# Placing the preceding sequence's steps behind the fourth product of a page pair, not the third

### Which function is being tuned?

```python
def key_inv_rms(rows, w_uk):
    kn = jnp.einsum('...kl,lhd->...khd', rows[..., :KV_LORA], w_uk)
    ss = jnp.sum(kn * kn, -1) + jnp.sum(rows[..., KV_LORA:] ** 2, -1)[..., None]
    return lax.rsqrt(ss / QK_DIM + EPS)

def mla_attend(q_eff, rows, r, mask, w_uk, w_uv):
    q_lat = jnp.einsum('...qhd,lhd->...qhl', q_eff[..., :NOPE_DIM], w_uk)
    s = (jnp.einsum('...qhl,...kl->...hqk', q_lat, rows[..., :KV_LORA])
         + jnp.einsum('...qhd,...kd->...hqk', q_eff[..., NOPE_DIM:], rows[..., KV_LORA:]))
    s = s * jnp.swapaxes(r, -1, -2)[..., :, None, :]
    p = jax.nn.softmax(jnp.where(mask, s, -jnp.inf), axis=-1)
    o_lat = jnp.einsum('...hqk,...kl->...qhl', p, rows[..., :KV_LORA])
    return jnp.einsum('...qhl,lhd->...qhd', o_lat, w_uv)
```

### What does the change do?

On TensorE and on VectorE the even steps of the preceding sequence, and the scores of the new tokens in page pair 3, stand behind product `n = 3` of their page pair and not behind `n = 2`. On VectorE the adds of product 3 are therefore done ahead of the step. ScalarE, GpSimd and the transfers have the same programs as before.

```diff
@@ TensorE, pairs(s, u, before, after) @@
                     for n in range(7):
                         for g in range(2):
                             product(s, q, n, g)
-                        if n == 2:
+                        if n == 3:
                             if before and 2 * q < STEPS:
                                 step(s - 1, 1 - u, 2 * q)
                             if 2 * q == STEPS:
@@ VectorE, pairs(s, u, before, after) @@
                     adds(s, q, 2)
+                    adds(s, q, 3)
                     if before and 2 * q < STEPS:
                         step(s - 1, 1 - u, 2 * q)
                     if 2 * q == STEPS:
                         new_scored(s, u)
-                    for n in range(3, 7):
+                    for n in range(4, 7):
                         adds(s, q, n)
```

### What did one profiled run look like?

How to read it: one execution, slowest core, us unless ns; L and a number is a source line. 1 busy time by engine, 2 the same in 40 slices (tenths; PEclk the granted TensorE clock), 3 DMA queues, 4 the chain that set the end, 5 groups by cost and what they waited for, 6 DMA issues and landing times. The chain is left out here.

```text
span 2346.0 us, 39399 instructions
## 1 busy us (share of the span) xinstructions
PE 2227.6 (95%) x13958; PEld 1903.7 (81%) x13958; DVE 1351.2 (58%) x2193; ACT 1111.9 (47%) x2840; POOL 1077.8 (46%) x712
## 2 busy tenths in 40 slices
PE   6999999999999999899999986999999999999799
PEld 5999889889898988689997764777777777777599
DVE  4766676767676767652125657556555565655510
ACT  4455545454545455443344545554444454544322
POOL 5555656565656565266660006333333333333165
PEclk8999999999999999899999987999999999999899
DMA  4564646464646465334442312212202112021544
GB/s 157 202 216 159 233 159 233 159 232 159 230 162 232 160 232 179 122 126 156 154 160 94 112 53 91 62 31 62 71 22 68 30 58 71 21 71 52 203 157 136
DMA packets 80349, 309.83 MB, mean 132 GB/s; under 512 B 14578, under 2 KB 21874, under 8 KB 54690
## 3 DMA queue, kind: packets, MB, share of 16 engines
q1 hardware_dynamic: 80162, 307.38, 38.9%
HBM read 279.56 MB, written 27.79 MB: 131 GB/s over the span
## 5 line engine op out<-in xcount | busy, mean ns | idle before, releaser
L703 POOL TENSOR_TENSOR w_lo<-raw,w_hi 128x1024 fp32r<-128x1024 f32 x218 | 540.1, 2498 | 370.3 <-ACT w_hi L915 370.2
L122 PE MATMUL bank<-h_hi,w_hi 128*128 128x304 f32 x1776 | 552.3, 311 | 17.3 <-DVE h_lo L334 6.2
L124 PE MATMUL bank<-h_hi,w_lo 128*128 128x304 f32 x1776 | 538.7, 303 | 0.0
L123 PE MATMUL bank<-h_lo,w_hi 128*128 128x304 f32 x1776 | 536.5, 302 | 0.0
L122 PE MATMUL bank<-b_hi,a_hi 128*128 128x512 f32 x896 | 362.9, 405 | 20.8 <-POOL a_lo L2447 8.3
L915 ACT ACTIVATE w_hi<-raw 128x1024 fp32r<-128x1024 f32 x216 | 216.6, 1050 | 344.4 <-PE bank L124 344.4
L122 PEld LDWEIGHTS bank<-h_hi,w_hi 128*128 128x128 f32 x1776 | 336.0, 189 | 32.8 <-DVE h_lo L334 8.1
L123 PE MATMUL bank<-b_lo,a_hi 128*128 128x512 f32 x896 | 356.0, 397 | 0.0
L124 PE MATMUL bank<-b_hi,a_lo 128*128 128x512 f32 x896 | 355.4, 397 | 0.0
L123 PEld LDWEIGHTS bank<-h_lo,w_hi 128*128 128x128 f32 x1776 | 337.1, 190 | 2.3 <-issue 1.7
L124 PEld LDWEIGHTS bank<-h_hi,w_lo 128*128 128x128 f32 x1776 | 336.5, 189 | 0.0
(11 more groups left out here) (384 smaller groups left out, 3947.8 us busy)
## 6 DMA issues: line engine op xcount, KB each, us to landing
raw<-in_a_units SPq DMA_DIRECT2D x112, 1024.0 KB, 5.0
raw<-in_b_in_units SPq DMA_DIRECT2D x20, 1024.0 KB, 4.9
past<-in_cache SPq DMA_DIRECT2D x64, 288.0 KB, 3.4
pt<-in_cache_t SPq DMA_DIRECT2D x64, 256.0 KB, 2.6
raw<-in_o_units SPq DMA_DIRECT2D x16, 1024.0 KB, 5.2
s_in<-in_state_in SPq DMA_DIRECT2D x31, 512.0 KB, 7.0
out_state_out<-s_in SPq DMA_DIRECT2D x31, 512.0 KB, 6.8
s_t<-in_state_t SPq DMA_DIRECT2D x15, 1024.0 KB, 6.4
```

Of the source, the lines that this page charges most:

```text
L122: nc.tensor.matmul(out, a[0], b[0], start=start, stop=False)
L123: nc.tensor.matmul(out, a[0], b[1], start=False, stop=False)
L124: return nc.tensor.matmul(out, a[1], b[0], start=False, stop=stop)
L703: nc.gpsimd.tensor_tensor(w_lo[u % 2][:, c], raw[u % 2][:, c], w_hi[u % 2][:, c].bitcast(F32), ALU.subtract).then_inc(lo_done, 1)
```

### How long did it take before?

| | |
|---|---|
| time, median of 3 | 2340.69 us |
| span of the profiled execution | 2346.0 us |
| TensorE (PE) busy | 2227.6 us, 95% |
| VectorE (DVE) busy | 1351.2 us, 58% |
| ScalarE (ACT) busy | 1111.9 us, 47% |
| GpSimd (POOL) busy | 1077.8 us, 46% |
| HBM traffic | 131 GB/s over the span |

### What happened to the run time?

Run time went down by 0.78%.

The kernel after the change took 2324.86 us (median of 4 runs, 2322.48 to 2330.84), the kernel before in the same comparison 2341.72 us (median of 4). The medians differ by 16.9 us, where the sum of the forecast took 16.6 us off. The ratio is 0.9922 with a 95% interval of 0.9905 to 0.994, which is 14 to 22 us: clear of noise, and outside the 0.2% that the forecast set.

What follows compares the result with a forecast made beforehand. TensorE was taken to bound the kernel where the change acts. 2340.7 us less waits of 10.0 and 6.6 us gave 2324.1 us; the forecast was 2324.5 us, range 2317 to 2334.

Steps and rivals of the forecast that it cites:

- the sum of the forecast: Whole kernel: 2340.7 us before, less TensorE's waits of 10.0 and 6.6 us, gives 2324.1 us.
- The two waits: TensorE at the turns of r (L2630) and of the softmaxed scores (L2637): 10.0 and 6.6 us, both should go whole.
- Room for the result: ScalarE's exponentials ahead of both turns read nothing of the fourth product, so their results come no later.
- That it has room: VectorE in step 4, the longest: its last operation, 0.74 us, ends at 1780.92, as the fourth product's first half does.
- ScalarE's copy in step 2: ScalarE would wait about a microsecond for the turn, ahead of squares that wait for VectorE anyway.
- The clock, the step that was off: TensorE's slow matmuls, 2 us lost per stretch; two more stretches in each of seven sequences would cost 28 us: 2352 us.
- Idleness that was not named: TensorE in the sample sequences: products follow each other without a wait, except the waits ahead of two turns.

### Why was the prediction right?

The main cause: TensorE sets the pace of the sample sequences, and before the change it stood still twice in each of seven sequences, ahead of two turns (transposes): about 1.4 us until ScalarE's exponentials for r were there, and 0.94 us until its exponential of the scores was there. The change puts one more product, 2.8 us of independent matmuls, ahead of both, and both waits go. A sequence, from its scores of the new tokens to those of the next and away from the places where the loop starts a new round, went from 94.84 to 92.29 us, and the kernel from 2341.72 to 2324.86 us, 16.9 us less.

Point by point:

- **The sum.** The two waits were read from the trace before as 10.0 and 6.6 us in 7 times each, and were taken off whole: 2324.1 us by the sum, 2324.5 us forecast, 2324.86 us measured. With the step of page pair 0 alone moved a sequence took 1.58 us less, with that of page pair 1 alone 0.96 us less, and with those of page pairs 2 and 3 alone nothing (ratio 0.9996). That the time came within 0.4 us of the forecast is luck: the four runs of the kernel after lie 8.4 us apart, and the interval of the gain is 14 to 22 us. The 0.4 us between the sum and the forecast had no reason given either. What bears the sum out is the time of a sequence, which repeats to 0.12 us.
- **A wait is longer than its row.** A sequence gained 2.55 us where its two waits were 1.45 and 0.94 us, 2.39 us together. The profile counts a wait from the end that it models for the matmul before it, but a large matmul took 0.40 us there while the next started 0.23 us after it. From the start of the last large matmul to the start of the turn of r it was 1.84 us before and 0.22 us after, 1.62 us less; for the turn of the scores it was 1.34 and 0.33 us, 1.01 us less. That more than covers the 0.16 us; the few hundredths too many stay open.
- **The waits and not the place.** Steps left where they were, with ScalarE's exponentials ahead of its eight squares instead, gave the same 92.29 us a sequence and 2324.03 us. So what counts is that the result is there when TensorE comes to it, and it can be had from either side.
- **Room for the result.** That ScalarE's results would come no later held: in the trace after, the exponentials for r ended 1.3 to 1.7 us and that of the scores 2.0 us ahead of the turns. The page "Perfetto Trace Analysis" of the Trainium skill, section "Optimization Strategy", advises to look for the gaps of the engine that binds, find the semaphore behind each, and have that dependency start sooner or end faster. This case agrees: with the exponentials started sooner the whole gain came. The change reaches the same from the other side: the engine comes to the wait later with other work in hand, and 2.8 us of products covered waits of at most 1.8 us.
- **VectorE.** That it has room held, and more than was argued. With TensorE's order changed alone, VectorE waited 6.45 us for the output ahead of adds that came due meanwhile, had the first of them done about half a microsecond before TensorE needed it, and a sequence still took 92.30 us; with VectorE's order changed alone nothing was gained (94.86 us). Its half of the change isn't needed for the gain.
- **ScalarE's copy in step 2.** For ScalarE's copy of the turned scores a wait of about a microsecond was forecast; 0.22 us at most was measured in the seven sequences. The turn's eight small matmuls took 0.71 us together, and ScalarE itself came only after its split of the fourth product's operand. This term was too large and cost nothing either way.
- **The clock, the step that was off.** The prediction feared that moving the small products nearer to the end of a page pair would bring more stretches at the half clock, at 2 us each. It took such a stretch, seen once, as something that the order of the products could multiply. None came at the new places: from 1600 to 1700 us the granted clock was 1.00 before and after, and between 1450 and 2180 us it fell only where the loop over sequences starts its second or third round, at one such place in the trace before and at both in the trace after. The stretch that the prediction had seen stands at such a place. It was also longer than the 2 us that were read: the 14 steps from one matmul to the next between 1717.13 and 1723.19 took 6.06 us, where 0.233 us each would make 3.3 us, so it cost about 2.8 us.
- **Idleness that was not named.** The prediction said that apart from the two waits the products follow each other without one. At the same two places of the loop TensorE stood idle for 2.52 and 2.37 us, with nothing to wait for. The change left that as it was (2.42 and 2.79 us after), so the sum took no harm.

### What carries over to other kernels?

When small steps of a neighbouring stage are interleaved into the work of the engine that binds, look for waits that come back with the same length and the same releaser in every round: their sum is about the gain of a later place, if the engine has independent work longer than the wait to put ahead. Check where the results become ready, and not only how busy the engines are: ScalarE was busy for half of the time (50.09 us of 100) and yet held up TensorE, as its exponentials stood behind eight squares. Before both sides of a hand-over are moved, test the side that waits: here the other engine's order made no difference, and making the result earlier was worth just as much.

### What did the runs show of the hardware?

At both turns of the loop over sequences, where its second and its third round begin, TensorE stood idle with nothing to wait for. The waits of the trace before from 1500 to 2160 us:

```profile
PE bank L122 <- issue: 4.9, 2, 2.5
```

At the first of them the granted clock then fell to half. Windows of the trace before, around this turn and around the other (columns: busy time and instructions of TensorE, its weight loads, VectorE, ScalarE, GpSimd, then the granted clock and the transfers):

```profile
1714.00:1716.00 2.00, 0.61 (x10) 0.19 (x5) 2.00 (x4) 0.92 (x2) 0.72 (x1) 1.00 0.12 34
1716.00:1723.00 7.00, 5.87 (x14) 4.62 (x15) 4.15 (x8) 0.86 (x2) 2.11 (x3) 0.52 0.27 84
1723.00:1730.00 7.00, 5.90 (x29) 4.54 (x27) 2.77 (x4) 5.02 (x25) 2.42 (x5) 0.99 0.00 0
...
1909.00:1912.00 3.00, 0.63 (x6) 0.35 (x5) 2.97 (x6) 0.59 (x2) 0.72 (x1) 1.00 0.33 107
1912.00:1916.00 4.00, 4.00 (x19) 3.24 (x18) 2.07 (x5) 1.50 (x3) 1.06 (x2) 1.00 0.28 82
```

Ahead of the first, TensorE had done the small matmuls of the scores, from 1713.15 to 1714.61, and then nothing for 2.52 us; the level fell from 2.4 to 1.2 GHz (0.52 over 7 us) and was back after that. At the other turn it stood idle for 2.37 us and the clock stayed at 1.00. In the trace after, the clock fell at both turns:

```profile
1711.00:1715.00 4.00, 4.00 (x12) 3.13 (x11) 1.77 (x4) 0.60 (x1) 1.43 (x3) 0.57 0.26 76
...
1899.00:1902.00 3.00, 2.68 (x6) 2.15 (x7) 2.14 (x4) 0.00 (x0) 0.00 (x0) 0.50 0.47 115
```

The page "TensorE: Matmul & The Clock Gate" of the Trainium skill, section "What's actually happening", says that the array's clock is at half after idleness and that activity releases it. The three half-clock stretches here agree with it, but the length of the idleness does not settle whether one comes. With ScalarE's exponentials made earlier, the clock fell behind 2.44 us of idleness at one turn and stayed at 1.00 behind 2.66 us at the other; over the traces of all eight kernels it fell at 12 of 16 such turns.

Idleness and half clock together cost about the same before and after. The two sequences that hold these turns took 99.80 and 97.70 us before, and 96.29 and 96.53 us after; above the undisturbed 94.84 and 92.29 us this is 7.8 us in all before and 8.2 us after. Why TensorE has 2.4 to 2.8 us without an instruction at these turns was not tried, and stays open.
